# Splitting the last unsplit weight pieces of a ConvFFN's up and down projections

**Profile.** One profiled execution on the slowest core, in us unless ns is written; L12 is line 12 of the kernel. 1 busy time (PEld: TensorE's weight loads), 2 busy tenths in 40 slices (PEclk: granted clock), 3 DMA queues, 4 the chain that ended last, 5 costly groups with the idle time before them and its releaser, 6 DMA issues.

```text
span 252.3 us, 3008 instructions; the slowest of 8 cores (249.5 to 252.3 us)
## 1 busy us (share of the span) xinstructions
PE 233.2 (92%) x1080; PEld 145.2 (58%) x1080; DVE 207.0 (82%) x219; ACT 180.4 (72%) x254; POOL 54.2 (21%) x44
## 2 busy tenths in 40 slices
PE   0699999999999999799999999799999999997793
PEld 0336687776666467466666654266666666685550
DVE  0314989795799999999859948999999999999934
ACT  2403885938979979888587848479999999998200
POOL 0001440002013000000000000220556667777210
PEclk9999999999999999999999999999999999999999
DMA  5999999999999999789999999999999999998201
GB/s 154 230 386 339 330 328 354 336 336 349 340 349 343 336 307 310 288 304 296 325 322 330 340 346 336 342 386 322 329 338 359 336 349 327 344 273 320 86 3 42
DMA packets 12297, 76.77 MB, mean 304 GB/s; under 512 B 1422, under 2 KB 1784, under 8 KB 3834
## 3 DMA queue, kind: packets, MB, share of 16 engines
q1 hardware_dynamic: 11760, 75.44, 89.0%
q10 hardware_dynamic: 522, 1.14, 1.7%
HBM read 76.04 MB, written 0.27 MB: 302 GB/s over the span
## 4 chain that ended last, share of the span: by engine, by line
PE 47%; DVE 44%; DMA 4%; issue 2%; ACT 1%; POOL 1%; SPq 0%; ACTq 0%
DVE stage_lo L989 32%; PE bank L469 12%; PE bank L471 11%; PE bank L470 11%; PE bank L482 4%; DMA stage<-w_q_dram 4%; DVE taps L1269 3%; PE bank L506 2%; PE bank L694 2%; DVE taps L1272 2%; DVE up_t L1275 2%; PE bank L702 1%; POOL stat L926 1%; DVE mem_lo L1017 1%; PE bank L703 1%
## 5 line engine op out<-in xcount | busy, mean ns | idle before, releaser
L989 DVE TENSOR_TENSOR stage_lo<-stage,w_hi 128x2048 fp32r<-128x2048 f32 (+1 forms) x65 | 146.1, 2277 | 8.2 <-ACT w_hi L724 8.1
L724 ACT ACTIVATE w_hi<-stage 128x2048 fp32r<-128x2048 f32 (+1 forms) x65 | 120.0, 1875 | 4.3 <-DMA stage<-w_mq_dram 3.3
L469 PE MATMUL bank<-w_hi,h_hi 128*66 128x512 f32 (+1 forms) x192 | 76.9, 400 | 1.4 <-DVE h_lo L1017 1.4
L470 PE MATMUL bank<-stage_lo,h_hi 128*66 128x512 f32 (+1 forms) x192 | 75.7, 394 | 0.0
L471 PE MATMUL bank<-w_hi,h_lo 128*66 128x512 f32 (+1 forms) x192 | 75.6, 394 | 0.0
L926 POOL TENSOR_TENSOR stat<-stat,neg_half 128x2 f32<-128x2 f32 (+3 forms) x7 | 11.2, 1599 | 143.5 <-DVE stat L1022 143.5
L469 PEld LDWEIGHTS bank<-w_hi,h_hi 128*66 128x66 f32 (+1 forms) x192 | 26.4, 138 | 18.0 <-DVE h_lo L1017 2.3
L471 PEld LDWEIGHTS bank<-w_hi,h_lo 128*66 128x66 f32 (+1 forms) x192 | 26.3, 137 | 18.2
L470 PEld LDWEIGHTS bank<-stage_lo,h_hi 128*66 128x66 f32 (+1 forms) x192 | 26.3, 137 | 15.3
L952 POOL TENSOR_TENSOR act<-up_t 128x128 f32<-128x128 f32 x11 | 19.0, 1731 | 33.0 <-ACT up_t L896 33.0
L742 ACT ACTIVATE tok<-bank,stat 66x512 f32<-66x512 f32 x14 | 9.6, 685 | 16.7 <-PE bank L482 9.0
(11 more groups left out here) (128 smaller groups left out, 220.7 us busy)
## 6 DMA issues: line engine op xcount, KB each, us to landing
stage<-w_up_dram SPq DMA_DIRECT2D x22, 1024.0 KB, 9.0
stage<-w_gate_dram SPq DMA_DIRECT2D x12, 1024.0 KB, 10.1
stage<-w_down_dram SPq DMA_DIRECT2D x8, 1024.0 KB, 10.7
stage<-w_conv_dram SPq DMA_DIRECT2D x6, 1024.0 KB, 26.0
stage<-w_branch_dram SPq DMA_DIRECT2D x6, 1024.0 KB, 6.1
stage<-w_o_dram SPq DMA_DIRECT2D x4, 1024.0 KB, 7.6
stage<-w_q_dram SPq DMA_DIRECT2D x4, 512.0 KB, 10.9
stage<-w_mk_dram SPq DMA_DIRECT2D x2, 1024.0 KB, 18.5
```

What stands on the lines that cost most here:

```text
L469: nc.tensor.matmul(dst, x_hi, hi, start=first, stop=False)
L470: nc.tensor.matmul(dst, x_hi, lo, start=False, stop=False)
L724: nc.scalar.activation(w_hi[:, s % SPLIT_SLOTS, 0:WIDTH[PIECES[n]]], staged(n), ACT.Copy).then_inc(hi_ready, 1)
L989: nc.vector.tensor_tensor(stage_lo[:, n % STAGE_SLOTS, part], staged(n), w_hi[:, s % SPLIT_SLOTS, part].bitcast(f32), ALU.subtract).then_i ...
```

**Timings so far.**

- time before, median of 2 runs: 254.08 us (253.97 to 254.19)
- profiled execution: its time, span of the slowest core: 254.15 us, 252.3 us
- spans of the 8 cores: 249.5 to 252.3 us
- granted TensorE clock: 0.996 to 1.0
- busy: TensorE / VectorE / ScalarE / GpSimd: 233.2 / 207.0 / 180.4 / 54.2 us
- VectorE, low parts (L989), 65: 146.1 us, 2277 ns each
- ScalarE, high parts (L724), 65: 120.0 us, 1875 ns each
- chain that ended last: TensorE 47%, VectorE 44% of the span
- read from HBM: 76.04 MB, 302 GB/s over the span

**Computes.**

```python
D_MODEL, SEQ, D_FF = 1024, 512, 2816
...
merged = g_conv * y_conv + g_attn * y_attn + g_mem * y_mem
x = x + jnp.einsum("bsd,de->bse", merged, w_o[l])

h = rms_norm(x, norm_ffn[l])
up = causal_dwconv(jnp.einsum("bsd,df->bsf", h, w_up[l]), ffn_conv_w[l], ffn_conv_b[l])
gt, val = jnp.split(up, 2, axis=-1)
x = x + jnp.einsum("bsf,fd->bsd", jax.nn.silu(gt) * val, w_down[l])
```

**Modification.** Every piece of up and down is split. Up (0,0) and (1,0) go through the three-pass product, and the first waits for the split of the first half of its input. Down's last three row blocks, still in six half-width pieces, go through the two-pass product; GpSimd splits all act rows, in pairs of blocks, and the zeroed half of act is gone. The number of pieces, their order and the loads are the same.

```diff
--- before.py
+++ after.py
@@ -52,9 +52,9 @@
 UP_CHUNKS = FB // 2
 
 
-WHOLE_ROWS = FB - 3
-DOWN = ([((b, b + 1), (0, 1)) for b in range(0, FB - 6, 2)] + [((b,), (0, 1)) for b in range(FB - 6, WHOLE_ROWS)]
-        + [((b,), (half,)) for half in range(2) for b in range(WHOLE_ROWS, FB)])
+LAST_ROWS = FB - 3
+DOWN = ([((b, b + 1), (0, 1)) for b in range(0, FB - 6, 2)] + [((b,), (0, 1)) for b in range(FB - 6, LAST_ROWS)]
+        + [((b,), (half,)) for half in range(2) for b in range(LAST_ROWS, FB)])
 Y_PARTS = [slice(0, COLS), slice(COLS, COLS + COLS // 2), slice(COLS + COLS // 2, D)]
 
 
@@ -185,8 +185,7 @@
 
 def whole(piece):
 
-    return (piece[0] in ("q", "kv") or (piece[0] == "up" and piece[1] < 2 and piece[-1] == 0)
-            or (piece[0] == "down" and DOWN[piece[-1]][0][0] >= WHOLE_ROWS))
+    return (piece[0] in ("q", "kv"))
 
 
 SPLITS = [piece for piece in PIECES if not whole(piece)]
@@ -298,8 +297,8 @@
         k_n = cut(2, KV, back=attention_width - QB * T)
         act_pair = sb("act_pair", [P, FB, 2 * OWN], f32r)
         taps = sb("taps", [P, 4, 4, OWN])
-        up_t, act = sb("up_t", [P, 3, 4, OWN]), sb("act", [P, 2, 2, 2 * OWN])
-        sb("rest_of_attention", [P, attention_width - FB * 2 * OWN - 16 * OWN - 12 * OWN - 8 * OWN])
+        up_t, act = sb("up_t", [P, 3, 4, OWN]), sb("act", [P, 2, 2, OWN])
+        sb("rest_of_attention", [P, attention_width - FB * 2 * OWN - 16 * OWN - 12 * OWN - 4 * OWN])
 
         def param(name, c=0):
             a = PARAM_AT[name] + c
@@ -670,10 +669,10 @@
             project(("wo", 1), m_hi, m_lo, parts=(1,), halfway=lambda: turn_x2(0))
 
 
-            wait_taken(pe, ("gain", 7))
-            project_whole(("up", 0), m_f, parts=(0,))
+            pe.wait_ge(gain_split, 5)
+            project(("up", 0), m_hi, m_lo, parts=(0,))
             turn_x2(1)
-            project_whole(("up", 1), m_f, parts=(0,))
+            project(("up", 1), m_hi, m_lo, parts=(0,))
             pe.wait_ge(gain_split, 6)
             project(("up", 0), m_hi, m_lo, parts=(1,))
             project(("up", 1), m_hi, m_lo, parts=(1,))
@@ -687,20 +686,12 @@
             down = [bank_for(("down", half)) for half in range(2)]
             for j, (row_blocks, halves) in enumerate(DOWN):
                 pe.wait_ge(act_ready, row_blocks[0] // 2 + 1)
-                if row_blocks[0] >= WHOLE_ROWS:
-                    w, b = whole_piece(("down", "piece", j)), row_blocks[0]
-                    for n, half in enumerate(halves):
-
-                        last = nc.tensor.matmul(down[half][:, :], act[:, b // 2 % 2, b % 2, :],
-                                                w[:, n * COLS:(n + 1) * COLS], start=False, stop=(b == FB - 1))
-                    signal(("down", "piece", j), last)
-                    continue
                 hi, lo = split_piece(("down", "piece", j))
                 for half in halves:
                     for k, b in enumerate(row_blocks):
                         at_k = slice(k * D + (half - halves[0]) * COLS, k * D + (half - halves[0] + 1) * COLS)
                         nc.tensor.matmul(down[half][:, :], act_pair[:, b, :], hi[:, at_k], start=(b == 0), stop=False)
-                        last = nc.tensor.matmul(down[half][:, :], act_pair[:, b, :], lo[:, at_k], start=False, stop=False)
+                        last = nc.tensor.matmul(down[half][:, :], act_pair[:, b, :], lo[:, at_k], start=False, stop=(b == FB - 1))
                 signal(("down", "piece", j), last)
                 if j == 0:
                     turn(("up", UP_CHUNKS - 1))
@@ -935,7 +926,6 @@
             nc.gpsimd.tensor_tensor(mprobs, mprobs, mden.unsqueeze(2).broadcast_to([T, MH, MEM]), ALU.mult)\
                 .then_inc(mprobs_ready, 1)
             root("x2")
-            nc.gpsimd.memset(act[:, :, :, OWN:2 * OWN], 0.0)
 
 
             chain = [0]
@@ -948,16 +938,12 @@
 
             def gated(i):
                 pool.wait_ge(silu_ready, i + 1)
-                first, end = 2 * i, min(2 * i + 2, WHOLE_ROWS)
-                product = nc.gpsimd.tensor_tensor(act[:, i % 2, :, 0:OWN], up_t[:, i % 3, 0:2, :], up_t[:, i % 3, 2:4, :], ALU.mult)
-                if first >= end:
-                    product.then_inc(act_ready, 1)
-                    return
+                pair = slice(2 * i, 2 * i + 2)
+                product = nc.gpsimd.tensor_tensor(act[:, i % 2, :, :], up_t[:, i % 3, 0:2, :], up_t[:, i % 3, 2:4, :], ALU.mult)
                 then(product)
-                made = act[:, i % 2, 0:end - first, 0:OWN]
-                then(nc.gpsimd.tensor_copy(act_pair[:, first:end, 0:OWN], made))
-                nc.gpsimd.tensor_tensor(act_pair[:, first:end, OWN:2 * OWN], made,
-                                        act_pair[:, first:end, 0:OWN].bitcast(f32), ALU.subtract).then_inc(act_ready, 1)
+                then(nc.gpsimd.tensor_copy(act_pair[:, pair, 0:OWN], act[:, i % 2, :, :]))
+                nc.gpsimd.tensor_tensor(act_pair[:, pair, OWN:2 * OWN], act[:, i % 2, :, :],
+                                        act_pair[:, pair, 0:OWN].bitcast(f32), ALU.subtract).then_inc(act_ready, 1)
 
             for i in range(UP_CHUNKS):
                 if i >= 2:
```

**Outcome.** Slower: a run takes 0.52% more time than it did.

The changed kernel takes 256.00 us (median of 39 runs, 255.0 at the lowest) against 254.66 us for the kernel before (median of 38 runs beside them). The ratio is 1.0052, 95% interval 1.0040 to 1.0064: about 1.3 us slower, clear of noise and well within 2%. In some executions of every kernel here some cores of one die run at a lower granted clock throughout and take longer; the ratios leave such executions out, and the readings by core such cores.

What follows compares the result with a forecast made beforehand. The prediction took VectorE to bound the kernel from about 154 us on. Up's +2.2 us and down's -1.1 us summed to +1.1 us, 255.2 us, 8 times in 10 between 253.8 and 257.2 us.

Steps and rivals of the forecast that it cites:

- VectorE bounds, so its work decides: From about 154 us on: VectorE sets the pace, busy 19.79 of 20.00 us between 180 and 200 us.
- One of the two low parts of up is free: Before the first residual addition: up (0,0)'s low part, about 2.24 us, fits VectorE's 3.46 us idle time.
- The other costs 2.2 us: After the second residual half: up (1,0)'s low part delays the norm's second half and all behind it, +2.2 us.
- The end is 1.1 us shorter: Down's tail: six low parts add 4.0 us, additions follow; VectorE ends at 248.7 us instead of 249.85 us, -1.1 us.
- TensorE's longer wait is worth nothing: On the two up pieces: TensorE gains a little, then waits longer, and that is worth nothing.
- a lower clock: TensorE after its longer wait: only this could carry the 257.5 us slower case past 2%; slower by over 2%, chance 0.04.
- the forecast of +1.1 us: Whole kernel: +2.2 us for up and -1.1 us for down's end sum to +1.1 us, 255.2 us.

Runs made afterwards that it cites:

- up's part alone: The changed kernel with only up (0,0) and (1,0) split, down's last three row blocks whole again: 257.19 us beside 255.09 us for the kernel before, ratio 1.0085.
- down's part alone: The changed kernel with only down's last three row blocks split, up (0,0) and (1,0) whole again: 254.05 us beside 255.09 us, ratio 0.9947.
- the other order on VectorE: The whole change, with two low parts moved behind the norm's second half and the mean: 255.74 us beside 255.09 us for the kernel before, ratio 1.0026.

**Why the prediction was right, and where one step of it missed.**

**Main cause.** The kernel became 1.3 us slower (ratio 1.0052) because the low part of up (1,0), 2.2 us of VectorE's time, was put where no later wait of VectorE takes it up, while the gain at the end was only 1.17 us. Up (1,0) is the first half of the contraction of up's chunk 1; a low part is the piece minus its fp32r copy, written by VectorE. With that piece used whole again, and all the rest of the change kept, the kernel was faster than before, 253.24 against 254.96 us (ratio 0.9941). With up's part alone the ratio was 1.0085, with down's part alone 0.9947. The two sizes make +1.03 us. The other 0.3 us is no larger than what the low clock did to single cores (below), but no run shows that it comes from there.

**VectorE bounds, so its work decides.** Said: what TensorE saves is worth nothing, and what VectorE gets to do is paid. Right. With extra products on TensorE that held its clock up, the time from VectorE's second residual addition to its last addition was 97.05 us on all eight cores, against 96.03 us before: +1.02 us, the sum of +2.20 and -1.17 read from VectorE's timeline.

**One of the two low parts of up is free.** Said: the one for up (0,0) fits into VectorE's 3.46 us wait ahead of the first residual addition. Right: it started at once, took 2.28 us, and the wait shrank to 1.26 us. With it split and up (1,0) whole, that stretch took 94.84 us, against 94.83 to 94.87 us with down's part alone.

**The other costs 2.2 us.** Said: the one for up (1,0) comes after the second residual addition and delays all behind it. Right: the norm's second half came 9.41 us after that addition instead of 7.21 us, on every core. VectorE does wait again later, but for engines that wait for VectorE themselves, so these waits moved along and took nothing up: 0.44 us for GpSimd before and after, and at the end 3.99 and 1.10 us before against 4.00 and 1.09 us with up's part alone.

**The end is 1.1 us shorter.** Said: six low parts at 0.66 us and four serial additions after them, against the 5.3 us of whole products. Measured: 3.97 us for the six, and 1.17 us less in all. The additions for down's first half had run beside TensorE's products; they now stand behind the last low part. TensorE's last products shrank from 5.31 us to twelve passes, two behind each of VectorE's low parts, and only 1.17 us of that came out at the end.

**TensorE's longer wait is worth nothing.** Said: TensorE gains a little on the two pieces of up, then waits longer, and that changes nothing. This step missed. The wait ahead of up (0,1), the next piece, grew from 1.41 to 4.70 us, the granted clock fell from 1.0 to 0.5, and 6 to 12 products then started 0.43 us apart instead of 0.23. The Trainium skill ("TensorE: Matmul & The Clock Gate", Part 1: The HAM clock gate) describes this two-level clock, full rate when TensorE is busy and half after idle time, and gives 426.7 ns from start to start for 512 columns at the low level; the trace agrees with its 0.43 us. The prediction had named a lower clock only as what could carry the time past 2%. On the core that saw most of it, the first chunk's taps came 20.92 us after the second residual addition instead of 20.21 us, since for a while TensorE and then ScalarE, and not VectorE, set the pace (ScalarE sat idle for 8.20 us until TensorE's products were done, and VectorE then 0.63 us for ScalarE's high part); three chunks on it was 1.0 us behind the kernel in which TensorE was kept busy. Cores differ in how long the slow products went on: on the slowest core from 164.75 us to about 170.0 us of its span, and there the first taps were 0.71 us late; on a core with 7 slow products from 163.3 us to about 166.3 us, and its first taps came at 20.21 us as if nothing had been.

**Why so little of it was left at the end.** The delay shifted GpSimd's work against VectorE's. Between two sets of taps VectorE writes two low parts, a pair, and GpSimd makes the product and the cast of the act rows. With both inside the pair the cast takes 2.2 us and the pair 4.75 us; with the cast behind the pair they take 0.29 and 4.48 us. The kernel in which TensorE was kept busy, both engines:

```profile
200.26 4.75 DVE L978 TENSOR_TENSOR stage_lo<-stage,w_hi 128x2048 fp32r<-128x2048 f32 x2
201.80 1.06 POOL L945 TENSOR_TENSOR act<-up_t 128x128 f32<-128x128 f32 x1 [2.35 <-ACT up_t L890]
202.93 2.23 POOL L947 CAST act_pair<-act 128x128 fp32r<-128x128 f32 x1
```

and the changed kernel on a core with 7 slow products:

```profile
198.97 4.48 DVE L975 TENSOR_TENSOR stage_lo<-stage,w_hi 128x2048 fp32r<-128x2048 f32 x2
...
202.05 1.72 POOL L942 TENSOR_TENSOR act<-up_t 128x128 f32<-128x128 f32 x1 [3.29 <-ACT up_t L887]
203.38 0.74 DVE L1255 TENSOR_TENSOR taps<-bank,params 128x256 f32<-128x256 f32 x2
203.84 0.29 POOL L944 CAST act_pair<-act 128x128 fp32r<-128x128 f32 x1
```

In the first the cast starts inside the low parts, in the second it lands behind them, beside the taps that VectorE reads from a bank. Of the slow pair it is the second low part that takes longer, 2.55 us instead of 2.28: GpSimd's product ends just after it has begun, and the cast then runs beside it. So the 0.27 us may be the product's doing and not the cast's: on every core of every run, low parts of 2.55 us had both, the end of the product and the cast, and low parts of 2.28 us had neither. A chunk takes 6.26 us with the overlap and 6.13 us without. The kernel before had seven slow pairs, and so had the one with TensorE kept busy; the changed one has three, on all cores. Four times 0.13 us is about 0.5 us; its cores with 6 or 7 slow products end 0.34 to 0.47 us under 97.05 us. The Trainium skill ("SBUF — State Buffer", Who interferes with whom) says that a VectorE instruction with two SBUF inputs contends with a GpSimd instruction that reads SBUF, and that the later one is blocked; the cast's 2.23 us agrees with that. The shift goes with the low clock inside one execution too. With up (1,0) whole, the three cores with slow products had three slow pairs, and took 94.48 to 94.53 us from the second residual addition to the last addition; the five without had seven, and took 94.84 or 94.85 us. With two low parts moved behind the norm's second half it was eight slow pairs with slow products and ten without. How the low clock moves GpSimd's product is argued from the traces; no run changed GpSimd's timing by itself.

On average the two effects nearly cancel: the mean over the eight cores was 97.12 us against 97.05 us without the low clock. So the forecast of +1.1 us held although this step was wrong, and in this part that is luck: the prediction had neither the cost nor what gave it back. In absolute terms the changed kernel took 256.00 us against the 255.2 us forecast, mostly since the kernel before took 254.66 us beside it and not the 254.08 us that the forecast started from. The chip's time is that of its slowest core, so the cores that lost (up to 0.53 us) count for more than those that gained; how much of the 1.3 us that is, the times of these runs don't resolve.

**What to carry to other kernels.**

Ask of each added instruction of the bounding engine where in its program order it lands, not how long it is: of two equal low parts one cost 0 and the other 2.2 us, because one stood ahead of a wait for work already under way, and behind the other came only waits for work that VectorE's own results set off. When work moves off the last engine of the tail, look for what used to run beside it (here the additions into y), since that becomes serial. And a longer wait of an engine with slack is not always free: read its granted clock after the wait.

**What the runs showed of the hardware that was not expected.**

- A 4.70 us wait in otherwise dense TensorE work halved its granted clock on all eight cores in the changed kernel, and waits of about 1.9 us were followed by the same on some cores: three of eight with up (1,0) whole, five of eight with the other order on VectorE. The 1.41 us wait of the kernel before did it on none in the profiled execution. Filling 4.5 us of the long wait with unused products kept the clock at 1.0 on all eight.
- After the short slowing of TensorE later work of two other engines was faster: GpSimd's 128x128 cast then lay behind VectorE's low parts and not beside them (cores with and without slow products differ so in one execution; how the one leads to the other is argued, above): 0.29 us for the cast instead of 2.23, 4.48 us for two low parts instead of 4.75.
